# A transformer step: the FFN up projection of seven of eight column pieces in seven-product 2x2 block form

**Profile.** One profiled execution on the slowest core, in us unless ns is written; L12 is line 12 of the kernel. 1 busy time (PEld: TensorE's weight loads), 2 busy tenths in 40 slices (PEclk: granted clock), 3 DMA queues, 4 the chain that ended last, 5 costly groups with the idle time before them and its releaser, 6 DMA issues.

```text
span 2851.2 us, 53824 instructions
## 1 busy us (share of the span) xinstructions
PE 2814.8 (99%) x22244; PEld 2699.8 (95%) x22244; DVE 887.8 (31%) x1311; ACT 774.5 (27%) x984; POOL 1194.6 (42%) x516
## 2 busy tenths in 40 slices
PE   9999999999999999999999999999999999999998
PEld 7999998777999888799999999999999999999998
DVE  4677837576222444422211001110001110011223
ACT  5221125444322111222322112221122221222222
POOL 2455344674444222344444444444444444444442
PEclk8999999999999999999999999999999999999999
DMA  6734344655333655433333333333333333333332
GB/s 188 142 100 102 101 145 149 189 169 192 110 92 108 195 193 192 156 89 95 90 95 89 95 88 92 92 89 95 88 95 89 94 90 89 95 88 95 89 94 91
DMA packets 506288, 329.86 MB, mean 116 GB/s; under 512 B 31049, under 2 KB 459951, under 8 KB 504751
## 3 DMA queue, kind: packets, MB, share of 16 engines
q1 hardware_dynamic: 471032, 294.02, 34.9%
q10 hardware_dynamic: 35163, 34.52, 4.3%
HBM read 309.02 MB, written 19.76 MB: 115 GB/s over the span
## 4 chain that ended last, share of the span: by engine, by line
PE 85%; issue 5%; DVE 4%; POOL 4%; ACT 1%; DMA 1%; SPq 0%; POOLq 0%; DVEq 0%; ACTq 0%
PE lin L1407 78%; POOL wlo L805 3%; POOL wlo L763 1%; PE aux L1684 1%; PE aux L1729 1%; DVE turn L2007 1%; PE lin L1624 1%; PE aux L1675 1%; PE lin L1497 0%; DVE rot L2007 0%; PE aux L1574 0%; DVE mixl L2007 0%; PE aux L1570 0%; DMA piece<-in_cache_mem_v 0%; DVE ca L2007 0%
## 5 line engine op out<-in xcount | busy, mean ns | idle before, releaser
L763 POOL TENSOR_TENSOR wlo<-raw,whi 128x1024 fp32r<-128x1024 f32 x428 | 1034.3, 2418 | 1508.9 <-ACT whi L842 1315.5
L842 ACT ACTIVATE whi<-raw 128x1024 fp32r<-128x1024 f32 x380 | 401.6, 1058 | 1412.3 <-PE lin L1407 1271.0
L1407 PE MATMUL lin<-fl,whi 128*128 128x260 f32 x2048 | 578.4, 282 | 0.0
L1407 PE MATMUL lin<-fh,wlo 128*128 128x260 f32 x2048 | 578.0, 282 | 0.0
L1407 PE MATMUL lin<-ml,whi 128*128 128x260 f32 x2048 | 577.6, 282 | 0.0
L1407 PE MATMUL lin<-fh,whi 128*128 128x260 f32 x2048 | 577.6, 282 | 0.0
L1407 PE MATMUL lin<-mh,whi 128*128 128x260 f32 x2048 | 577.5, 282 | 0.0
L1407 PE MATMUL lin<-mh,wlo 128*128 128x260 f32 x2048 | 577.3, 282 | 0.0
L1407 PEld LDWEIGHTS lin<-fh,wlo 128*128 128x128 f32 x2048 | 385.9, 188 | 0.0
L1407 PEld LDWEIGHTS lin<-mh,wlo 128*128 128x128 f32 x2048 | 385.6, 188 | 0.0
L1407 PEld LDWEIGHTS lin<-ml,whi 128*128 128x128 f32 x2048 | 385.5, 188 | 0.0
(11 more groups left out here) (430 smaller groups left out, 4474.9 us busy)
## 6 DMA issues: line engine op xcount, KB each, us to landing
raw<-in_w_up SPq DMA_DIRECT2D x128, 512.0 KB, 4.0
raw<-in_w_down SPq DMA_DIRECT2D x128, 512.0 KB, 3.9
raw<-in_w_in SPq DMA_DIRECT2D x60, 512.0 KB, 3.9
raw<-in_w_out SPq DMA_DIRECT2D x32, 512.0 KB, 3.9
raw<-in_w_q SPq DMA_DIRECT2D x32, 512.0 KB, 4.0
piece<-in_cache_mem_k SPq DMA_DIRECT2D x32, 512.0 KB, 6.2
piece<-in_cache_mem_v SPq DMA_DIRECT2D x32, 512.0 KB, 5.3
raw<-in_w_o SPq DMA_DIRECT2D x32, 512.0 KB, 3.9
```

What stands on the lines that cost most here:

```text
L763: pool.tensor_tensor(wlo[:, slot, :], raw[:, slot % 2, :], whi[:, slot, :].bitcast(F32), ALU.subtract).then_inc(s.w_lo, 1)
L842: act.activation(whi[:, slot, :], raw[:, slot % 2, :], ACT.Copy).then_inc(s.w_hi, 1)
L1407: mm = pe.matmul(lin[:, 2 * i + f, 0:HALF], w, m[:, k, HALF * f:HALF * f + HALF], start=(n == 0 and part == 0), stop=(n == KT - 1 and part ...
```

**Timings so far.**

| what | value |
|---|---|
| time, median of 3 runs (lowest to highest) | 2848.25 us (2843.25 to 2854.43) |
| profiled execution, span | 2851.2 us |
| PE busy | 2814.8 us (99%) |
| POOL busy | 1194.6 us (42%) |
| DVE busy | 887.8 us (31%) |
| ACT busy | 774.5 us (27%) |
| chain that ended last, PE's share | 85% |
| of it the projections' matmuls (line 1407) | 78% |
| FFN up, matmuls | 3 x 2048 |
| FFN down, matmuls | 3 x 2048 |

**Computes.**

```python
def rmsnorm(x, g):
    xf = x.astype(jnp.float32)
    y = xf * lax.rsqrt(jnp.mean(xf * xf, axis=-1, keepdims=True) + EPS)
    return (y * g.astype(jnp.float32)).astype(x.dtype)
...
    h = h + o.astype(h.dtype) @ p['w_o']

    xm = rmsnorm(h, p['norm_mlp_g'])
    h = h + jnp.square(jax.nn.relu(xm @ p['w_up'])) @ p['w_down']
...
y_prompt = rmsnorm(hp, final_norm_g)
y_sample = rmsnorm(hs, final_norm_g)
```

**Modification.** The FFN goes in 8 chunks of 1024 hidden columns instead of 4 of 2048. In chunk 0 the up projection runs as before. In chunks 1 to 7 it goes by quads: a quad is two hidden tiles by two token halves, with the 16 feature blocks in two groups of 8, and it is computed by seven products of weight sums with activation sums instead of eight. Each product is 8 blocks x 3 parts = 24 matmuls of 260 columns. The activation sums (`th`, `tl`) are built once, during chunk 0, by DVE and ACT. The weight sums (`S1`, `S2`, `A21` in place) are built by DVE for every quad, and DVE also makes all low parts from down unit 2 of chunk 0 on; POOL has none after that. The results are put together by ACT and DVE from five PSUM banks. The sum tables take SBUF room, so the residual goes to DRAM (`hscr`), and every down tile of every chunk loads its piece, adds and (but in the last chunk) stores it. The root mean square factor of the FFN's norm is no longer multiplied in ahead of relu but, squared, behind the down projection. `raw` has four buffers in this stage.

```diff
-T_END = T_MLP + 16 * N_CHUNK
+KF = 8
+N_CHUNK = DFF // (KF * P)
+QUADS = KF // 2
+U_DOWN = 4 * (T_MLP + QUADS)
+PRODUCTS = 7
+U_CHUNK = PRODUCTS * QUADS + KT
+SLOT = (0, 1, 2, 3, 0, 1, 3)
...
+        hr_in, HR_IN = (s.h_in, s.kh_in, s.vh_in), (48, 64, 64)
+        hr_st, HR_ST = (s.xs_st, s.ys_st), (64 + 16 * KT, 576)
+        S1, S2 = sums[:, 0, :], sums[:, 1, :]
+        A11, A22, A21, A12 = RAW4
+        SOURCE = (A11, A22, S2, A21, S1, A12, S2)
+        BANK_A, BANK_D, BANK_C, BANK_B = (aux[:, b, 0:HALF] for b in range(4))
+        BANK_E = lin[:, 3, 0:HALF]
+        MOVES = ((mh[:, 0, 0:KF, :], ml[:, 0, 0:KF, :]), (th[:, 3], tl[:, 3]), (th[:, 1], tl[:, 1]),
+                 (th[:, 2], tl[:, 2]), (th[:, 0], tl[:, 0]), (mh[:, 0, KF:KT, :], ml[:, 0, KF:KT, :]),
+                 (mh[:, 1, KF:KT, :], ml[:, 1, KF:KT, :]))
...
+            def load_quad(c, q):
+                for r, (i, j) in enumerate(((0, 0), (1, 1), (1, 0), (0, 1))):
+                    if q == 0:
+                        n = unit_of(c - 1, KT - 4 + r)
+                        sp.wait_ge(s.w_hi, n + 1)
+                        sp.wait_ge(s.w_lo, n + 1)
+                    else:
+                        Q = quad_of(c, q - 1)
+                        sp.wait_ge(s.s_sum, 4 * Q + (3, 2, 3, 4)[r])
+                        sp.wait_ge(s.w_lo, product_of(c, q - 1, (0, 1, 3, 5)[r]) + 1)
+                    col = KF * P * c + 256 * q + P * i
+                    load_raw4(r, kp(io["w_up"])[:, KF * j:KF * j + KF, col:col + P])
+            def load_down(c, n):
+                r = n % 4
+                if n >= 4:
+                    m = unit_of(c, n - 4)
+                    sp.wait_ge(s.w_hi, m + 1)
+                    sp.wait_ge(s.w_lo, m + 1)
+                elif c == 0:
+                    if r < 2:
+                        sp.wait_ge(s.w_hi, U_DOWN - 1 + r)
+                        sp.wait_ge(s.w_lo, U_DOWN - 1 + r)
+                    else:
+                        sp.wait_ge(s.pe_unit, U_DOWN)
+                        sp.wait_ge(s.t_dve, 2 * KF)
...
+            def hi_product(c, q, k):
+                Q = quad_of(c, q)
+                r = (0, 1, None, None, None, 3, None)[k]
+                n, back = product_of(c, q, k), 3 if k in (0, 1, 6) and (q > 0 or k == 6) else 4
+                if r is not None:
+                    hi_unit(n, SLOT[k], SOURCE[k], r, group_of(c, q), back)
+                else:
+                    act.wait_ge(s.s_sum, 4 * Q + {2: 2, 3: 3, 4: 1, 6: 4}[k])
+                    act.wait_ge(s.pe_unit, n - back + 1)
+                    act.activation(whi[:, SLOT[k], :], SOURCE[k], ACT.Copy).then_inc(s.w_hi, 1)
+            def hidden(c, tile, buf, count):
+                act.wait_ge(s.up_sq, count - 1)
+                act.activation(buf, buf, ACT.Square).then_inc(s.up_sq, 1)
+                act.wait_ge(s.up_sq, count)
+                act.activation(fh[:, tile, :], buf, ACT.Copy).then_inc(s.hid_hi, 1)
...
+            def quad(c, q):
+                Q = quad_of(c, q)
+                hi_product(c, q, 2)
+                hi_product(c, q, 3)
+                if q > 0:
+                    hidden_even(c, q - 1)
+                act.wait_ge(s.pe_unit, product_of(c, q, 0) + 1)
+                act.activation(p1[:], BANK_A, ACT.Copy).then_inc(s.up_sq, 1)
+                for k in (4, 5, 6):
+                    hi_product(c, q, k)
+                if q < QUADS - 1:
+                    hi_product(c, q + 1, 0)
+                else:
+                    hi_down(c, 0)
+                hidden_odd(c, q)
+                if q < QUADS - 1:
+                    hi_product(c, q + 1, 1)
+                else:
+                    hi_down(c, 1)
+                act.wait_ge(s.pe_unit, product_of(c, q, 5) + 1)
+                act.wait_ge(s.hid_lo, KF * c + 2 * q)
+                act.activation(c1[:, 0:HALF], BANK_A, ACT.Relu).then_inc(s.up_sq, 1)
...
+            def combined(k):
+                act.wait_ge(s.t_dve, 2 * k + 1)
+                act.activation(th[:, :, k, :], tsum[:], ACT.Copy).then_inc(s.up_sq, 1)
...
+            def product(c, q, k, out, first, last):
+                pe.wait_ge(s.w_lo, product_of(c, q, k) + 1)
+                hi, lo = MOVES[k]
+                for kk in range(KF):
+                    wh = whi[:, SLOT[k], P * kk:P * kk + P]
+                    wl = wlo[:, SLOT[k], P * kk:P * kk + P]
+                    for part, (w, m) in enumerate(((wh, hi), (wh, lo), (wl, hi))):
+                        mm = pe.matmul(out, w, m[:, kk, :], start=(first and kk == 0 and part == 0),
+                                       stop=(last and kk == KF - 1 and part == 2), skip_group_check=True)
+                mm.then_inc(s.pe_unit, 1)
+            def quad(c, q):
+                Q = quad_of(c, q)
+                if not (isinstance(c, int) and c == 1 and q == 0):
+                    pe.wait_ge(s.up_sq, act_n(Q - 1, 4))
+                product(c, q, 0, BANK_A, True, True)
+                product(c, q, 1, BANK_D, True, True)
+                product(c, q, 2, BANK_C, True, True)
+                pe.wait_ge(s.tile_free, O_DOWN + KT * c)
+                product(c, q, 3, BANK_E, True, True)
+                if not (isinstance(c, int) and c == 1 and q == 0):
+                    pe.wait_ge(s.q_ev, 5 * Q)
+                product(c, q, 4, BANK_B, True, True)
+                pe.wait_ge(s.up_sq, act_n(Q, 1))
+                product(c, q, 5, BANK_A, False, True)
+                pe.wait_ge(s.q_ev, 5 * Q + 4)
+                product(c, q, 6, BANK_B, False, True)
...
             with pe.Fori(1, N_CHUNK) as c:
-                with pe.Fori(0, 8) as p:
-                    pair(16 * c + p + T_MLP, 32 * c + 2 * p + O_MLP, mh, ml)
-                with pe.Fori(0, 8) as p:
-                    pair(16 * c + p + (T_MLP + 8), 32 * c + 2 * p + (O_MLP + 16), fh, fl, (s.hid_lo, 16 * c))
+                for u in range(QUADS):
+                    quad(c, u)
+                down(c, HID_ORDER[1])
...
+            def combined(k):
+                for j in range(2):
+                    tt(msum[:, j, :, :], mh[:, :, KF * j + k, :].bitcast(F32), ml[:, :, KF * j + k, :].bitcast(F32), ALU.add)
+                tt(tsum[:, 0, :], msum[:, 0, 1, :], msum[:, 0, 0, :], ALU.subtract)
+                tt(tsum[:, 2, :], msum[:, 1, 1, :], msum[:, 0, 1, :], ALU.subtract)
+                tt(tsum[:, 1, :], msum[:, 1, 1, :], tsum[:, 0, :], ALU.subtract)
+                tt(tsum[:, 3, :], tsum[:, 1, :], msum[:, 1, 0, :], ALU.subtract, s.t_dve)
+                v.wait_ge(s.up_sq, 4 * (k // 2) + 2 + k % 2 + 1)
+                tt(tl[:, :, k, :], tsum[:], th[:, :, k, :].bitcast(F32), ALU.subtract, s.t_dve)
...
+            def lo_unit(n, slot, src):
+                v.wait_ge(s.w_hi, n + 1)
+                if n == unit_of(0, 2):
+                    v.wait_ge(s.w_lo, n)
+                v.tensor_tensor(wlo[:, slot, :], src, whi[:, slot, :].bitcast(F32), ALU.subtract).then_inc(s.w_lo, 1)
...
+            def sum_of(c, q, k):
+                Q = quad_of(c, q)
+                g = 16 * (group_of(c, q) + 1)
+                if k == 1:
+                    v.wait_ge(s.raw1, ARRIVED[1] + g)
+                    v.wait_ge(s.rawx0, ARRIVED[2] + g)
+                    v.tensor_tensor(S1, A21, A22, ALU.add).then_inc(s.s_sum, 1)
+                if k == 2:
+                    v.wait_ge(s.raw0, ARRIVED[0] + g)
+                    v.wait_ge(s.s_sum, 4 * Q + 1)
+                    if q > 0:
+                        v.wait_ge(s.w_lo, product_of(c, q - 1, 6) + 1)
+                    v.tensor_tensor(S2, S1, A11, ALU.subtract).then_inc(s.s_sum, 1)
+                if k == 3:
+                    v.tensor_tensor(A21, A11, A21, ALU.subtract).then_inc(s.s_sum, 1)
+                if k == 4:
+                    v.wait_ge(s.rawx1, ARRIVED[3] + g)
+                    v.wait_ge(s.w_lo, product_of(c, q, 2) + 1)
+                    v.tensor_tensor(S2, A12, S2, ALU.subtract).then_inc(s.s_sum, 1)
...
+            def corner(c, q):
+                Q = quad_of(c, q)
+                v.wait_ge(s.pe_unit, product_of(c, q, 6) + 1)
+                v.wait_ge(s.hid_lo, KF * c + 2 * q + 1)
+                v.tensor_tensor(c1[:, HALF:TOK], u2[:], BANK_B, ALU.add).then_inc(s.q_ev, 1)
+            def quad(c, q):
+                Q = quad_of(c, q)
+                sum_of(c, q, 3)
+                lo_product(c, q, 2)
+                if q > 0:
+                    corner(c, q - 1)
+                lo_product(c, q, 3)
+                if q > 0:
+                    hidden_even(c, q - 1)
+                lo_product(c, q, 4)
+                v.wait_ge(s.pe_unit, product_of(c, q, 2) + 1)
+                v.wait_ge(s.up_sq, act_n(Q, 1))
+                v.tensor_tensor(u2[:], p1[:], BANK_C, ALU.add).then_inc(s.q_ev, 1)
+                lo_product(c, q, 5)
+                sum_of(c, q, 4)
+                v.wait_ge(s.pe_unit, product_of(c, q, 3) + 1)
```

(240 more changed lines are left out.)

121 lines of the change are left out of this document (74 added, 47 removed).

**Outcome.** Faster: a run takes 1.4% less time than it did.

The changed kernel takes 2810.93 us (median of 4 runs, 2809.52 to 2812.39) against 2849.93 us before (4 runs); the ratio is 0.9864, 95% interval 0.9849 to 0.9879. That is 39 us faster, half of what the left-out matmuls are worth.

What follows compares the result with a forecast made beforehand. The prediction took the FFN to be bound by TensorE: 2848 us, less 80 for the matmuls left out, plus 19 exposed, gives 2787 us, range 2772 to 2820, with chances of 0.91 faster, 0.03 the same, 0.06 slower.

Steps and rivals of the forecast that it cites:

- Matmuls left out: 80 us.: FFN chunks 1 to 7: one product in eight removed, 672 matmuls or 80 us, all on the path.
- A quad's 17 us of DVE work hide behind 20.1 us of products.: Quads: DVE's added low parts, sums and other operations take 17 us, fitting behind seven products of 20.1 us, 85% full.
- The 3 us for handoffs inside quads: Inside the quads: handoffs were expected to expose perhaps 3 us.
- DVE at a slow rate that some of its operations show beside POOL, as the danger (3070 us).: Quads: two-operand DVE operations take 2.4 us per 1024 elements, a quad 31 us; kernel near 3070 us; slower: chance 0.06.
- Residual in DRAM covered by two tiles of lookahead.: Down units: under 1.1 MB more to load and store in 5.7 us, covered by two tiles of lookahead.
- At each chunk's first quad, 7 to 9 us in all, because DVE's sums are about 1 us late for the third product: Each chunk's first quad: DVE starts sums only behind the last down tile, delaying the third product; 7 to 9 us altogether.
- After chunk 0, once 6 to 10 us, for two rounds of sums and a load.: Before down unit 2: two rounds of activation sums (about 11 us) and a 4.0 us load expose 6 to 10 us once.
- 19 forecast: FFN: 19 us expected exposed, from chunks' first quads, the wait before down unit 2 and handoffs inside quads.

**Why the prediction was right in direction and 24 us short.**

The forecast was 2787 us, in a range of 2772 to 2820; measured were 2810.9, inside the range. The main cause of the outcome: one product in eight left out brings its 80 us, and 41 of them are given back, 26.5 in chunk 0, where the activation sums are built, and 14.5 in the seven quad chunks, mostly at the loop's head. With all work kept and the sums placed one pair earlier (and ScalarE's roundings ahead of them) the kernel took 2788.6 us instead of 2810.9, and chunk 0 lost 5.2 us instead of 26.5; with TensorE's loop written out alone it took 2800.1, and the seven chunks 8.3 us less.

- *Matmuls left out: 80 us.* Right. 672 fewer, and seven chunks at 174.0 us for 1440 matmuls against 172 at the pace of before.
- *A quad's 17 us of DVE work hide behind 20.1 us of products.* Right: low parts took 1217 to 1227 ns in the quads, as priced (1.22 us), and no product but the first or third of a chunk waited. The 3 us for handoffs inside quads didn't show.
- *DVE at a slow rate that some of its operations show beside POOL, as the danger (3070 us).* It did not come, since POOL is idle from chunk 1 on. Its rate was misread, too: the 1.22 us for 520 elements is the mean of four operations, three of 0.70 us and one of 2.77. The mechanism is there, though: in the run with two of ScalarE's roundings moved forward, POOL's low parts fell on the sums, and a 0.43 us addition took 2.51 us. The Trainium skill, "SBUF — State Buffer", section "Summary: rules for kernel authors", says that when DVE has two SBUF inputs while GpSimd reads SBUF, the second to issue blocks until the first is done; the trace agrees (POOL's low part ran from 1413.89 for 2.65 us, DVE's addition from 1414.32 to 1416.83).
- *Residual in DRAM covered by two tiles of lookahead.* Right: in chunks 2 to 7 DVE's eviction waited for TensorE (88 times, 277.5 us in all) and its additions never for a load, which landed after 3.3 us at the median. A down tile moves 260 KB in and 260 KB out, half of the 1.1 MB that the forecast allowed.
- *At each chunk's first quad, 7 to 9 us in all, because DVE's sums are about 1 us late for the third product.* Nearly the right size, by luck: the reason was another. 10.4 us went in six gaps ahead of the first product, with no engine to wait for, a cost that the forecast put at nothing; they vanished with the loop written out, so they are the turn of a loop of 1440 matmuls and their weight loads. DVE's lateness was 0.6 us, in the first chunk only, hidden behind the gaps in the others; without them it was 4.2 us in seven chunks. Behind one of the six gaps the matmuls also ran at a lower clock: written out, the seven chunks were 8.3 us shorter, 6.8 of it idle time.
- *After chunk 0, once 6 to 10 us, for two rounds of sums and a load.* This is the step that failed, the term mis-sized by 16.5 to 20.5 us: chunk 0 lost 26.5. The round was priced well (5.8 us each, 11 for two), but only the last two of eight were looked at, and only as work in front of a load. Missed were three things. ScalarE works in order, so the sums' copies of a pair held the roundings of the pair after next: two stalls of 2.0 and 2.8 us inside the up stage and one of 2.6 at its end, though neither ScalarE nor POOL was short of time (POOL had stood idle for 18.8 us when it got the first of these low parts to make). The chain at the end is longer than sums and load: tile 7's square and split ahead of it, and the load took 5.6 us there, with rounding, low part and an eviction behind it, 10.4 us of idle time beyond the 11.5 us that the first two down units cover. And each of these gaps was paid again at the clock: some 7 us by estimate, in stretches of 10 us whose granted clock was 0.55 to 0.97.

Together these close the account: 26.5 + 14.5 given back against 19 forecast is 22 of the 24 us by which the forecast was short, and the other 2 are that its sum began at 2848 us where the kernel before measured 2849.9 beside the changed one.

**What to carry to other kernels.**

When a tuned pipeline gets new side work, price where it stands in each engine's program, not only its busy time: an in-order engine that waits for one neighbour also holds what the others need from it, and the same 46 us of sums cost 21 us in one place and next to nothing one pair earlier, with ScalarE's roundings ahead of them. Look at the stage that prepares the new scheme as closely as at its steady state. And a loop body of thousands of instructions has a head of its own: look at the first instruction of each turn for idle time that waits for nothing.

**What the runs showed of the hardware.**

- The turn of TensorE's loop over 1440 matmuls and as many weight loads cost 1.5 to 2.0 us each time; the loop of before, over 192 matmuls, showed no gap in a row of its turns. The Trainium skill, "Runtime: NRT & Kernel Launch", section "Instruction fetch mechanics", says that a taken branch whose target is not in the instruction memory's current window forces a fetch ahead of execution; the gaps and their end with the loop written out agree, and so does the queue of instructions, which moved 51 packets of 16 KB in chunks 1 to 4 as a loop and 45 written out. No run here tried a size between, or told the branch from the rest of a turn.
- Behind a gap of 2.04 us TensorE first ran on at full clock and then fell to the lower of its two levels (1.2 GHz, matmuls 0.217 us apart instead of 0.12) until 1412.7 us. The changed kernel's timeline of TensorE there:

```profile
1409.18 0.29 PE L1643 MATMUL lin<-mh,whi 128*128 128x260 f32 x1
1409.30 0.39 PE L1643 MATMUL lin<-ml,whi 128*128 128x260 f32 x1
1409.49 0.42 PE L1643 MATMUL lin<-mh,wlo 128*128 128x260 f32 x1
1409.71 0.42 PE L1643 MATMUL lin<-mh,whi 128*128 128x260 f32 x1
...
1412.52 0.39 PE L1643 MATMUL lin<-ml,whi 128*128 128x260 f32 x1
1412.74 0.28 PE L1643 MATMUL lin<-mh,wlo 128*128 128x260 f32 x1
```

  In the run with two of ScalarE's roundings moved forward, a gap of 2.7 us at nearly the same place was followed by a granted clock of 1.00, and of the six gaps at the head of the loop only the one that ended at 2265.3 us was followed by a lower one (0.57 from 2266 to 2270 us). So the length of a gap alone doesn't tell whether it is paid twice.
